# Products of seven merged in PSUM, the input's sums spread over the first tiles, and down's input rounded a pair sooner

## The chip, the cores and the metric

One core of one Trainium2 chip. The metric is the device time of one launch, in microseconds; the median of three runs of the kernel before is 2621.23 (2619.73 to 2622.73). TensorE's granted clock in the profiled execution is 0.994 of full speed.

## What is computed

The program is a hybrid network of 512 tokens by 1024 features in float32: a first block (Fourier mixer and state-space mixer), then two layers of

```python
h = h + 0.5 * rmsnorm_2(swiglu(rmsnorm_2(h, norm_g[0]), ffn1_gu, ffn1_down), norm_g[1])
... (in-projection, HGRN2, windowed attention, spatial gating, out-projection)
h = h + 0.5 * rmsnorm_2(swiglu(rmsnorm_2(h, norm_g[4]), ffn2_gu, ffn2_down), norm_g[5])
...
def swiglu(x, w_gu, w_down):
    gate, up = jnp.split(x @ w_gu, 2, axis=-1)
    return (jax.nn.silu(gate) * up) @ w_down
```

The change touches the `swiglu` alone, which runs four times: x is 1024 wide, gate and up are 2816 wide each (22 tiles of 128), and down brings it back to 1024.

## The kernel before, in words

Everything is held transposed: features on the 128 partitions, 512 tokens in the free dimension. A float32 product is made of three float32r products: every operand is cut into a high part and the rest (`whi`, `wlo` of the weights; `xhi`, `xlo` of the input; `act_hi`, `act_lo` of down's input), and TensorE computes hi*hi, hi*lo and lo*hi (lines 2161, 2162, 2171).

**Weights** come in units of eight 128x128 blocks, through a ring of three slots. SyncE loads a unit into `raw`; ScalarE rounds it to `whi` (line 606) once TensorE has done with the unit three before; GpSimd makes `wlo = raw - whi` in four pieces (line 495, in `low_part`) and counts up the semaphore `unit_split`, for which TensorE waits before the unit's first matmul.

**A gate/up stage** (`gu`) has 44 output tiles, as 22 pairs of gate and up; four such stages run, in layers 0 and 1. Its first four tiles (the leads, units 0 to 3) are computed together, each k as soon as the normed input's tile k is there; then tile 4 (unit 4), tile 5 and so on, one unit each. TensorE adds up the squares in bank 4 ahead of tile 4 (line 2249), and ScalarE makes `inv_rms` of it (lines 679, 682). Nothing of the input is scaled by it: VectorE multiplies each result by `inv_rms` when it takes it out of PSUM (lines 2026 and 2029).

**Thirteen of the 22 pairs** (`SUM_PAIRS`: 4, 5, 6, 8, 9, 10, 12, 13, 14, 16 to 19) use seven half-sized products for eight (`sum_pair`, lines 2190 to 2192). They need four sums and differences of the input's quarters (`x_sums`, VectorE, line 1958, then `x_sums_hi` by ScalarE, line 1137, and `x_sums_lo` by VectorE, line 1984, all before pair 4), and of each unit's weights (`w_sums` by GpSimd, `sum_part`; `w_sums_hi` ScalarE, line 617; `w_sums_lo` VectorE, line 1978; beside it `wlo` of the half unit, VectorE, line 1970). A product of seven lies in four banks, b to b+3, and VectorE merges it: lines 2003 and 2006 into `merged`, line 2011 into `tmp[0]` (gate), line 2014 into `tmp[2]` (up), lines 2019 and 2021 multiply both by `inv_rms`, ScalarE takes the silu in place (line 1161), and line 2041 multiplies the two into `act_raw` (the event `act_formed`). Pairs alternate between banks 4 to 7 and 0 to 3, so pair j+2 needs the banks of pair j.

**Down** takes `act_hi` (ScalarE, line 1143) and `act_lo` (VectorE, line 1991) of the 22 tiles, in order of k, 66 matmuls for each of its eight tiles.

All engines run in program order, with waits on semaphores that events (`done`, `after`) name; `bank_of=t` at an event says that it frees the banks of tile t. VectorE's order in a pair j is: `whole_low`, `sum_low`, the merging and scaling, then `act_formed`, then `whole_low` of the next unit.

Of the kernel before, what the change touches and what calls it, by code (L numbers as in the profile page):

```python
# [24 lines left out]
ALU = mybir.AluOpType  # L25
# [6 lines left out]
HALF = SEQ // 2  # L32
# [107 lines left out]
class Events:  # L140
# [16 lines left out]
    def done(self, name, *keys, bank_of=None):  # L157
        s = self.sem(name)
        self.n[name] += 1
        for key in keys:  # L160
            assert (name, key) not in self.values, (name, key)
            self.values[name, key] = self.n[name]
        if bank_of is not None:
            self.freed[bank_of] = (name, self.n[name])
        return s, 1

    def after(self, name, key):
        if self.counted is None:
            return self.sem(name), 1
        return self.sem(name), self.counted[0][name, key]  # L170
# [62 lines left out]
def build(nc, a, out, counted, stages):  # L233
# [4 lines left out]
    with ctx:  # L238
# [354 lines left out]
        def _(act):  # L593
# [528 lines left out]
            for layer in range(DEPTH):  # L1122
                for s in range(4):
# [8 lines left out]
                    high_parts(units_to(q) + SLOTS + 4)  # L1132
                    if s in (0, 2):
                        gu = ("gu", layer, s // 2)
                        for n in range(4):
                            act.wait_ge(*after("x_summed", (q, n)))
                            act.activation(x_sums_hi[:, n], x_sums[:, n], ACT.Copy).then_inc(*done("x_sum_high", (q, n)))

                        def act_highs(ks):

# [4 lines left out]
                        for j in range(FT):  # L1145
                            own = units_to(q) + 2 * j
                            high_parts(own + SLOTS + 1)
                            sum_highs(own + SLOTS)
                            if j in SUM_PAIRS:
                                act.wait_ge(*after("product", ("first_sum", q, j)))  # L1150
                                if j > SUM_PAIRS[0]:
                                    act.wait_ge(*after("merged", (q, SUM_PAIRS[SUM_PAIRS.index(j) - 1], 2)))
                                act.activation(merged[:, 0], bank[acc_of[first_tile[gu] + 2 * j]][:, 0:HALF], ACT.Copy)\
                                    .then_inc(*done("first_copied", (q, j)))
                            if j == FT - 1:
                                act_highs(range(8, 12))
                            tile_ready(gu, 2 * j + 1, KT)
                            high_parts(own + SLOTS + 2)
                            sum_highs(own + SLOTS + 1)
                            act.wait_ge(*after("gate_scaled", (q, j)))  # L1160
                            act.activation(tmp[0][:], tmp[0][:], ACT.Silu).then_inc(*done("silu", (q, j)))  # L1161
                            if j == FT - 3:
                                act_highs(range(4))
                            elif j == FT - 2:
                                act_highs(range(4, 8))
                        high_parts(units_to(q) + 2 * FT + SLOTS)
                        act_highs(range(12, FT))
                        y_out(("down", layer, s // 2), q, FT, y_over_x)
                    elif s == 1:

# [53 lines left out]
        def _(v):  # L1224
# [715 lines left out]
            for layer in range(DEPTH):  # L1940
                for s in range(4):
# [5 lines left out]
                        boundary(before, y, q, gains(before[0], 2 * before[1] + 1), gains(layer, 2 * s))  # L1947
                    if s == 1:
                        hgrn_clear(layer)
                    if s in (0, 2):  # L1950
                        x_parts = x_whole[:, :, :].rearrange("p (g i) (e t) -> p i e g t", i=2, e=2)
                        for n, (x_i, x_e, less) in enumerate(((0, 1, x_parts[:, 0, 0]), (1, 1, x_parts[:, 0, 1]),
                                                              (1, 1, x_sums[:, 0]), (1, 0, x_sums[:, 2]))):
                            if n == 0:
                                v.wait_ge(*after("x_whole", (q, KT - 1)))
                            elif n >= 2:
                                v.wait_ge(*after("x_summed", (q, (0, 2)[n - 2])))
                            v.tensor_tensor(x_sums[:, n], x_parts[:, x_i, x_e], less, ALU.subtract)\
                                .then_inc(*done("x_summed", (q, n)))
                    v.wait_ge(*after("inverse", ("pre", q)))  # L1960
                    if s in (0, 2):
                        gu = ("gu", layer, s // 2)
# [31 lines left out]
                        for j in range(FT):  # L1994
                            t = first_tile[gu] + 2 * j
                            b = acc_of[t]

                            whole_low(own + 2 * j + 3)
                            sum_low(own + 2 * j + 2)
                            if j in SUM_PAIRS:  # L2000
                                v.wait_ge(*after("product", (gu, 2 * j + 1)))
                                v.wait_ge(*after("first_copied", (q, j)))
                                v.tensor_tensor(merged[:, 5], merged[:, 0], bank[b + 2][:, 0:HALF], ALU.add)\
                                    .then_inc(*done("merged", (q, j, 0)))
                                v.wait_ge(*after("merged", (q, j, 0)))
# [8 lines left out]
                                v.tensor_tensor(tmp[2][:].rearrange("p (e t) -> p e t", e=2),  # L2014
                                                merged[:, 4].unsqueeze(1).broadcast_to([P, 2, HALF]),
                                                bank[b + 1].rearrange("p (e t) -> p e t", e=2), ALU.add)\
                                    .then_inc(*done("merged", (q, j, 3), bank_of=t + 1))
# [3 lines left out]
                                v.tensor_tensor(tmp[2][:], tmp[2][:], inv_rms[:], ALU.mult).then_inc(*done("up_scaled", (q, j)))  # L2021
                            else:
                                v.wait_ge(*after("product", (gu, 2 * j)))
                                if j:
                                    v.wait_ge(*after("act_formed", (q, j - 1)))
                                v.tensor_tensor(tmp[0][:], acc[b][:], inv_rms[:], ALU.mult)\  # L2026
                                    .then_inc(*done("gate_scaled", (q, j), bank_of=t))
# [16 lines left out]
                        act_lows(range(12, FT))  # L2044
# [898 lines left out]
```

## Time and profile before

| | us |
|---|---|
| median of three runs | 2621.23 |
| the profiled execution, its own time | 2622.12 |
| its span | 2620.3 |
| TensorE busy with matmuls | 2550.8 |
| VectorE busy | 1601.3 |
| GpSimd busy | 1556.9 |
| ScalarE busy | 1113.5 |

The profiled execution is 0.9 us above the median, and its span 1.8 us short of its own time. The columns of a group are: how many instructions, their busy time, the mean of one, and the idle time of the engine just ahead of them with what ended it. Ends of matmuls are modelled: of matmuls of 512 columns in a row each is 0.39 long, and the next starts 0.23 after it, so loss is read from starts.

### The profile page before, as it was taken

To read this page: it belongs to the slowest core of one execution; us is meant where nothing else is said; L and a number is where in the kernel's file an instruction comes from. 1 tells how busy PE (TensorE), PEld (TensorE's weight loads), DVE (VectorE), ACT (ScalarE), POOL (GpSimd) and SP (SyncE) were. 2 spreads that over 40 slices of the span, in tenths; PEclk is the share of its full clock that TensorE was granted. 3 is DMA by queue.
4 is the path that set the end of the run, shared out by engine and by line. 5 is a ranking of instruction groups with operands and counts; after the bars stand their busy time and mean duration, and the time that the engine had idled before them with its cause. 6 is when DMAs were issued, how large, how long until landed. Compare 5 with 4: busy or idle time off the path is not lost.

```text
span 2620.3 us, 37635 instructions
## 1 busy us (share of the span) xinstructions
PE 2550.8 (97%) x14236; PEld 2133.9 (81%) x14236; DVE 1601.3 (61%) x2181; ACT 1113.5 (42%) x1674; POOL 1556.9 (59%) x1736
## 2 busy tenths in 40 slices
PE   7999999999999999999999999999999999999997
PEld 3888777778998877778998887999887777999886
DVE  7888667537884067738884047777128656787125
ACT  6323323535444244555344246434334455434334
POOL 1334377548996544138996545998544325998543
PEclk9999999999999999999999999999999999999999
DMA  7212111222322322022322322233222102233222
GB/s 293 74 58 96 52 45 41 82 95 97 105 97 97 105 86 70 29 70 91 105 97 97 105 97 73 98 107 103 97 89 79 65 33 81 97 105 105 97 96 74
DMA packets 63843, 234.59 MB, mean 90 GB/s; under 512 B 7360, under 2 KB 8000, under 8 KB 63168
## 3 DMA queue, kind: packets, MB, share of 16 engines
q1 hardware_dynamic: 61616, 223.06, 24.9%
q10 hardware_dynamic: 2064, 9.26, 1.0%
q8 instruction: 113, 1.85, 0.3%
q14 instruction: 50, 0.41, 0.0%
HBM read 230.00 MB, written 2.10 MB: 89 GB/s over the span
## 4 chain that ended last, share of the span: by engine, by line
PE 73%; POOL 10%; DVE 8%; issue 6%; ACT 3%; DMA 1%; SPq 0%; POOLq 0%; ACTq 0%; DVEq 0%
PE banks L2171 13%; PE banks L2161 13%; PE banks L2162 13%; POOL wlo L495 6%; PE banks L2190 4%; PE banks L2192 4%; PE banks L2191 4%; PE banks L2593 2%; PE banks L2599 2%; PE banks L2594 2%; DVE banks L1261 1%; POOL w_sums L512 1%; PE banks L2289 1%; PE banks L2379 1%; POOL w_sums L509 1%
## 5 line engine op out<-in xcount | busy, mean ns | idle before, releaser
L495 POOL TENSOR_TENSOR wlo<-raw,whi 128x256 fp32r<-128x256 f32 x1168 | 943.3, 841 | 965.3 <-ACT whi L606 965.1
L606 ACT ACTIVATE whi<-raw 128x1024 fp32r<-128x1024 f32 (+1 forms) x396 | 394.0, 1000 | 424.8 <-PE banks L2171 284.5
L2161 PE MATMUL banks<-xhi,whi 128*128 128x512 f32 x1088 | 431.0, 396 | 13.3 <-DVE tmp L2026 11.1
L2162 PE MATMUL banks<-xhi,wlo 128*128 128x512 f32 x1088 | 425.7, 391 | 0.0
L2171 PE MATMUL banks<-xlo,whi 128*128 128x512 f32 x1120 | 411.0, 395 | 2.2 <-DVE xlo L1269 2.2
L1233 DVE TENSOR_TENSOR sq_sum<-sq_sum,tmp 128x512 f32<-128x512 f32 x52 | 37.2, 715 | 423.1 <-ACT tmp L638 423.1
L2171 PE MATMUL banks<-act_lo,whi 128*128 128x512 f32 x704 | 274.8, 390 | 0.4
L2161 PEld LDWEIGHTS banks<-xhi,whi 128*128 128x128 f32 x1088 | 205.5, 189 | 61.1 <-DVE tmp L2026 12.3
L2171 PEld LDWEIGHTS banks<-xlo,whi 128*128 128x128 f32 x1120 | 210.5, 189 | 51.2 <-issue 3.8
L2162 PEld LDWEIGHTS banks<-xhi,wlo 128*128 128x128 f32 x1088 | 205.5, 189 | 43.6 <-issue 1.9
L1978 DVE TENSOR_TENSOR w_sums_lo<-w_sums,w_sums_hi 128x1024 fp32r<-128x1024 f32 x104 | 164.3, 1580 | 83.2 <-ACT w_sums_hi L617 83.2
L2161 PE MATMUL banks<-act_hi,whi 128*128 128x512 f32 x512 | 199.7, 390 | 0.4
L2162 PE MATMUL banks<-act_hi,wlo 128*128 128x512 f32 x512 | 199.3, 389 | 0.0
L2190 PE MATMUL banks<-x_sums_hi,w_sums_hi 128*128 128x256 f32 x624 | 177.1, 284 | 1.6 <-DVE w_sums_lo L1978 1.6
L2192 PE MATMUL banks<-x_sums_lo,w_sums_hi 128*128 128x256 f32 x624 | 176.6, 283 | 0.0
L2191 PE MATMUL banks<-x_sums_hi,w_sums_lo 128*128 128x256 f32 x624 | 176.6, 283 | 0.0
L2171 PEld LDWEIGHTS banks<-act_lo,whi 128*128 128x128 f32 x704 | 132.1, 188 | 31.2 <-DVE act_lo L1991 3.8
L512 POOL TENSOR_TENSOR w_sums<-w_sums,raw 128x256 f32<-128x256 f32 x104 | 156.0, 1500 | 0.0
L617 ACT ACTIVATE w_sums_hi<-w_sums 128x1024 fp32r<-128x1024 f32 x104 | 109.9, 1056 | 60.8 <-POOL w_sums L515 60.6
L1970 DVE TENSOR_TENSOR wlo<-raw,whi 128x512 fp32r<-128x512 f32 x104 | 119.7, 1176 | 11.8 <-ACT whi L606 11.3
L1161 ACT ACTIVATE tmp<-tmp 128x512 f32<-128x512 f32 x88 | 55.3, 628 | 164.7 <-DVE tmp L2019 155.8
L2190 PEld LDWEIGHTS banks<-x_sums_hi,w_sums_hi 128*128 128x128 f32 x624 | 119.8, 192 | 2.6 <-DVE w_sums_lo L1978 2.6
(498 smaller groups left out, 6118.5 us busy)
## 6 DMA issues: line engine op xcount, KB each, us to landing
raw<-in_stream SPq DMA_DIRECT2D x396, 512.0 KB, 3.2
ada_raw<-in_stream SPq DMA_DIRECT2D x24, 512.0 KB, 7.3
h<-in_x ACTq DMA_DIRECT2D x2, 2048.0 KB, 9.1
out<-h SPq DMA_DIRECT2D x4, 512.0 KB, 2.6
ctx_raw<-in_ctx ACTq DMA_DIRECT2D x1, 1024.0 KB, 13.5
dft_t<-in_dft_t ACTq DMA_DIRECT2D x1, 1024.0 KB, 4.7
ple_raw<-in_ple ACTq DMA_DIRECT2D x2, 512.0 KB, 3.2
mixpar<-in_mixpar ACTq DMA_DIRECT2D x2, 384.0 KB, 3.8
```

The source lines that it names most:

```text
L495: piece = pool.tensor_tensor(wlo[:, i, s], raw[:, i, s], whi[:, i, s].bitcast(F32), ALU.subtract)
L512: pool.tensor_tensor(s[:, S2], s[:, S1], w[:, A11], ALU.subtract).then_inc(*done("w_added", (u, 2)))
L606: act.activation(whi[:, u % SLOTS, used], raw[:, u % SLOTS, used], ACT.Copy)\
L617: act.activation(w_sums_hi[:, u % SLOTS], w_sums[:, u % SLOTS], ACT.Copy).then_inc(*done("sum_high", u))
L1970: v.tensor_tensor(wlo[:, i, 0:4], raw[:, i, 0:4], whi[:, i, 0:4].bitcast(F32), ALU.subtract)\
L1978: v.tensor_tensor(w_sums_lo[:, i], w_sums[:, i], w_sums_hi[:, i].bitcast(F32), ALU.subtract)\
L2161: pe.matmul(acc[acc_of[t]][:], whi[:, u % SLOTS, i], x_h, start=(k == 0), stop=False, skip_group_check=split)
L2162: pe.matmul(acc[acc_of[t]][:], wlo[:, u % SLOTS, i], x_h, start=False, stop=False, skip_group_check=split)
L2171: mm = pe.matmul(acc[acc_of[t]][:], whi[:, u % SLOTS, i], x_l, start=False, stop=(k == k_tiles - 1), skip_group_check=leading and m < leads)
L2190: pe.matmul(dst, w_h, x_h, start=first and (half == 0 or bank_ is bank[b + 3]), stop=False, skip_group_check=True)
L2191: pe.matmul(dst, w_l, x_h, start=False, stop=False, skip_group_check=True)
L2192: return pe.matmul(dst, w_h, x_l, start=False, stop=last, skip_group_check=True)
```

## The change

1. **In PSUM.** The merged gate and up of a pair of seven are written back over banks b+2 and b+1 (not to `tmp[0]` and `tmp[2]`); the scalings read them there; silu writes into bank b+2 (in the plain pairs: bank b), and `act_formed` reads it there. So the gate tile's banks are free at `act_formed`, and the up tile's at `up_scaled`. The two last merges no longer wait for the `act_formed` of the pair before.
2. **Sums of the input.** Of the four `x_sums` only the first stays ahead of the stage's first scaling. The second follows the scalings of pair 0, the third and fourth those of pair 1; ScalarE rounds them after the silus of pairs 0 and 1; VectorE makes the four `x_sums_lo` at the head of pair 2.
3. **Down's input.** At pair 20 VectorE makes eight `act_lo` (before four), at pair 21 the next eight, and six after `act_formed` of the last pair (before ten). ScalarE's `act_hi` go four at pair 19, eight at pair 20, four and six at pair 21.

```diff
@@ scalar: gate/up @@
+                        def x_sum_highs(ns):
+                            for n in ns:
+                                act.wait_ge(*after("x_summed", (q, n)))
+                                act.activation(x_sums_hi[:, n], x_sums[:, n], ACT.Copy).then_inc(*done("x_sum_high", (q, n)))
...
-                                act_highs(range(8, 12))
+                                act_highs(range(12, 16))
...
-                            act.activation(tmp[0][:], tmp[0][:], ACT.Silu).then_inc(*done("silu", (q, j)))
+                            act.activation(bank[acc_of[first_tile[gu] + 2 * j] + 2 * (j in SUM_PAIRS)], tmp[0][:], ACT.Silu)\
+                                .then_inc(*done("silu", (q, j)))
...
-                                act_highs(range(4, 8))
+                                act_highs(range(4, 12))
+                            elif j < 2:
+                                x_sum_highs((2 * j, 2 * j + 1))
...
-                        act_highs(range(12, FT))
+                        act_highs(range(16, FT))
@@ vector: gate/up @@
                     if s in (0, 2):
...
+                        x_sum(0)
                     v.wait_ge(*after("inverse", ("pre", q)))
...
+                            if j == 2:
+                                for n in range(4):
+                                    x_sum_low(n)
...
-                                v.wait_ge(*after("act_formed", (q, j - 1)))
                                 v.wait_ge(*after("merged", (q, j, 1)))
-                                v.tensor_tensor(tmp[0][:].rearrange("p (e t) -> p e t", e=2), merged[:, 0:2],
-                                                banks[:, b:b + 3:2, HALF:], ALU.add)\
-                                    .then_inc(*done("merged", (q, j, 2), bank_of=t))
+                                v.tensor_tensor(bank[b + 2].rearrange("p (e t) -> p e t", e=2), merged[:, 0:2],
+                                                banks[:, b:b + 3:2, HALF:], ALU.add).then_inc(*done("merged", (q, j, 2)))
...
+                                v.wait_ge(*after("act_formed", (q, j - 1)))
                                 v.wait_ge(*after("merged", (q, j, 2)))
-                                v.tensor_tensor(tmp[0][:], tmp[0][:], inv_rms[:], ALU.mult).then_inc(*done("gate_scaled", (q, j)))
+                                v.tensor_tensor(tmp[0][:], bank[b + 2], inv_rms[:], ALU.mult).then_inc(*done("gate_scaled", (q, j)))
...
-                            if j < 2:
-                                x_sum_low(2 * j)
-                                x_sum_low(2 * j + 1)
-                            if j == FT - 2:
-                                act_lows(range(4))
+                            if j == 0:
+                                x_sum(1)
+                            elif j == 1:
+                                x_sum(2)
+                                x_sum(3)
+                            elif j == FT - 2:
+                                act_lows(range(8))
                             elif j == FT - 1:
-                                act_lows(range(4, 12))
+                                act_lows(range(8, 16))
...
-                            v.tensor_tensor(act_raw[:, j], tmp[0][:], tmp[2][:], ALU.mult)\
-                                .then_inc(*done("act_formed", (q, j)))
+                            v.tensor_tensor(act_raw[:, j], bank[b + 2 * (j in SUM_PAIRS)], tmp[2][:], ALU.mult)\
+                                .then_inc(*done("act_formed", (q, j), bank_of=t))
```

The orders of TensorE, GpSimd and SyncE are the same in both kernels. VectorE at the start of the second gate/up stage, before (`tmp_70` is `tmp[0]`, `tmp_72` is `tmp[2]`):

```order
L1233 TENSOR_TENSOR sq_sum<-sq_sum,banks 128x512
L1958 TENSOR_TENSOR x_sums<-x_whole 128x1024 x2
L1958 TENSOR_TENSOR x_sums<-x_whole,x_sums 128x1024 x2
L2026 TENSOR_TENSOR tmp_70<-banks,inv_rms 128x512
L2029 TENSOR_TENSOR tmp_72<-banks,inv_rms 128x512
L1984 TENSOR_TENSOR x_sums_lo<-x_sums,x_sums_hi 128x1024 x2
L2041 TENSOR_TENSOR act_raw<-tmp_70,tmp_72 128x512
```

and now:

```order
L1238 TENSOR_TENSOR sq_sum<-sq_sum,banks 128x512
L1965 TENSOR_TENSOR x_sums<-x_whole 128x1024
L2039 TENSOR_TENSOR tmp_70<-banks,inv_rms 128x512
L2041 TENSOR_TENSOR tmp_72<-banks,inv_rms 128x512
L1965 TENSOR_TENSOR x_sums<-x_whole 128x1024
L2055 TENSOR_TENSOR act_raw<-banks,tmp_72 128x512
L2039 TENSOR_TENSOR tmp_70<-banks,inv_rms 128x512
L2041 TENSOR_TENSOR tmp_72<-banks,inv_rms 128x512
L1965 TENSOR_TENSOR x_sums<-x_whole,x_sums 128x1024 x2
L2055 TENSOR_TENSOR act_raw<-banks,tmp_72 128x512
L1994 TENSOR_TENSOR x_sums_lo<-x_sums,x_sums_hi 128x1024 x4
```

Three of the four sums moved behind scalings, and all four low parts behind the second pair. ScalarE at the same place, now (before, `x_sums_hi` x4 stood ahead of the first silu):

```order
L1163 ACTIVATE banks<-tmp_70 128x512
L1139 ACTIVATE x_sums_hi<-x_sums 128x1024 x2
L1163 ACTIVATE banks<-tmp_70 128x512
L1139 ACTIVATE x_sums_hi<-x_sums 128x1024 x2
```

The silus moved ahead of the roundings, and write to PSUM. VectorE at the last two pairs of a stage, before:

```order
L1991 TENSOR_TENSOR act_lo<-act_raw,act_hi 128x512 x8
L2041 TENSOR_TENSOR act_raw<-tmp_70,tmp_72 128x512
L1991 TENSOR_TENSOR act_lo<-act_raw,act_hi 128x512 x4
L1991 TENSOR_TENSOR act_lo<-act_raw,act_hi_late 128x512 x6
```

and now:

```order
L2001 TENSOR_TENSOR act_lo<-act_raw,act_hi 128x512 x8
L2055 TENSOR_TENSOR act_raw<-banks,tmp_72 128x512
L2001 TENSOR_TENSOR act_lo<-act_raw,act_hi_late 128x512 x6
```

The eight of the last pair are now tiles 8 to 15 (before 4 to 11), and six stand behind the last `act_raw` where ten stood.

## Rows read from the trace of the kernel before

**Rows 1.** The page: the span, and its part 1, busy time of each engine.
```profile
span 2620.3 us, 37635 instructions
...
PE 2550.8 (97%) x14236; PEld 2133.9 (81%) x14236; DVE 1601.3 (61%) x2181; ACT 1113.5 (42%) x1674; POOL 1556.9 (59%) x1736
```
**Rows 2.** Waits of TensorE: who was waited for, us in total, times, longest us.
```profile
PE banks L2161 <- DVE tmp L2026: 11.1, 3, 3.7
...
PE banks L2190 <- DVE w_sums_lo L1978: 1.6, 5, 0.3
```
**Rows 3.** Timeline of TensorE, second gate/up stage: start us, us, operation, idle before.
```profile
1190.87 1.49 PE L2171 MATMUL banks<-xlo,whi 128*128 128x512 f32 x4
1196.06 0.47 PE L2161 MATMUL banks<-xhi,whi 128*128 128x512 f32 x1 [3.70 <-DVE tmp L2026]
```
**Rows 4.** Timeline of GpSimd, 1189.5 to 1195.8 and 1399.6 to 1405.
```profile
1189.59 6.33 POOL L495 TENSOR_TENSOR wlo<-raw,whi 128x256 fp32r<-128x256 f32 x4 [5.46 <-ACT whi L606]
...
1400.39 2.84 POOL L495 TENSOR_TENSOR wlo<-raw,whi 128x256 fp32r<-128x256 f32 x4 [0.70 <-ACT whi L606]
```
**Rows 5.** Timeline of VectorE from 1189.2 to 1195.9.
```profile
1189.10 2.89 DVE L1958 TENSOR_TENSOR x_sums<-x_whole 128x1024 f32<-128x1024 f32 x2
1191.91 3.42 DVE L1958 TENSOR_TENSOR x_sums<-x_whole,x_sums 128x1024 f32<-128x1024 f32 x2
1195.25 0.68 DVE L2026 TENSOR_TENSOR tmp<-banks,inv_rms 128x512 f32<-128x512 f32 x1
```
**Rows 6.** Timeline of ScalarE around the same place.
```profile
1191.47 0.69 ACT L679 ACTIVATE inv_rms<-banks,small 128x512 f32<-128x512 f32 x1 [1.02 <-PE banks L2249]
1192.19 0.63 ACT L682 ACTIVATE inv_rms<-inv_rms 128x512 f32<-128x512 f32 x1
...
1201.96 1.05 ACT L606 ACTIVATE whi<-raw 128x1024 fp32r<-128x1024 f32 x1
```
**Rows 7.** Timeline of GpSimd and TensorE, the same place of the first gate/up stage.
```profile
600.13 5.99 POOL L495 TENSOR_TENSOR wlo<-raw,whi 128x256 fp32r<-128x256 f32 x4 [2.36 <-ACT whi L606]
...
606.26 0.47 PE L2161 MATMUL banks<-xhi,whi 128*128 128x512 f32 x1
```
**Rows 8.** Groups by line and shape on VectorE: xcount | busy us, mean ns.
```profile
L1984 DVE TENSOR_TENSOR x_sums_lo<-x_sums,x_sums_hi 128x1024 fp32r<-128x1024 f32 x16 | 24.5, 1569 | 0.6 <-ACT x_sums_hi L1137 0.6
L2011 DVE TENSOR_TENSOR tmp<-merged,banks 128x512 f32<-128x512 f32 x52 | 35.3, 678 | 1.7
L1261 DVE SCALAR_TENSOR_TENSOR banks<-y_over_x,par,banks 128x512 f32<-128x512 f32 x28 | 21.0, 748 | 0.1
L2019 DVE TENSOR_TENSOR tmp<-tmp,inv_rms 128x512 f32<-128x512 f32 x52 | 40.5, 779 | 0.0
L2021 DVE TENSOR_TENSOR tmp<-tmp,inv_rms 128x512 f32<-128x512 f32 x52 | 55.1, 1059 | 0.0
L2041 DVE TENSOR_TENSOR act_raw<-tmp,tmp 128x512 f32<-128x512 f32 x88 | 81.6, 928 | 9.2 <-ACT tmp L1161 8.0
```
**Rows 9.** TensorE: first matmul of pairs 17, 18, 19, 20, of down's tiles 0, 1.
```profile
1351.43 0.28 PE L2190 MATMUL banks<-xhi,whi 128*128 128x256 f32 x1
1361.51 0.28 PE L2190 MATMUL banks<-xhi,whi 128*128 128x256 f32 x1
1371.90 0.36 PE L2190 MATMUL banks<-xhi,whi 128*128 128x256 f32 x1
1382.64 0.40 PE L2161 MATMUL banks<-xhi,whi 128*128 128x512 f32 x1
1404.43 0.39 PE L2161 MATMUL banks<-act_hi,whi 128*128 128x512 f32 x1
1420.12 0.39 PE L2161 MATMUL banks<-act_hi,whi 128*128 128x512 f32 x1
```
**Rows 10.** VectorE at the end of the same stage.
```profile
1380.96 0.69 DVE L2041 TENSOR_TENSOR act_raw<-tmp,tmp 128x512 f32<-128x512 f32 x1 [0.17 <-ACT tmp L1161]
...
1405.24 7.09 DVE L1991 TENSOR_TENSOR act_lo<-act_raw,act_hi 128x512 fp32r<-128x512 f32 x8
```

More of the change, by code:

```diff
@@ L1134, in _ @@
                         gu = ("gu", layer, s // 2)
-                        for n in range(4):
-                            act.wait_ge(*after("x_summed", (q, n)))
-                            act.activation(x_sums_hi[:, n], x_sums[:, n], ACT.Copy).then_inc(*done("x_sum_high", (q, n)))
+                        def x_sum_highs(ns):
+                            for n in ns:
+                                act.wait_ge(*after("x_summed", (q, n)))
+                                act.activation(x_sums_hi[:, n], x_sums[:, n], ACT.Copy).then_inc(*done("x_sum_high", (q, n)))
                         def act_highs(ks):
@@ L1949, in _, with x_sum @@
                         hgrn_clear(layer)
-                    if s in (0, 2):
[L1951 to L1959, printed above, removed]
+                    x_parts = x_whole[:, :, :].rearrange("p (g i) (e t) -> p i e g t", i=2, e=2)
+                    x_terms = ((0, 1, x_parts[:, 0, 0]), (1, 1, x_parts[:, 0, 1]), (1, 1, x_sums[:, 0]), (1, 0, x_sums[:, 2]))
+                    def x_sum(n):
+                        x_i, x_e, less = x_terms[n]
+                        if n == 0:
+                            v.wait_ge(*after("x_whole", (q, KT - 1)))
+                        elif n >= 2:
+                            v.wait_ge(*after("x_summed", (q, (0, 2)[n - 2])))
+                        v.tensor_tensor(x_sums[:, n], x_parts[:, x_i, x_e], less, ALU.subtract)\
+                            .then_inc(*done("x_summed", (q, n)))
+                    if s in (0, 2):
+                        x_sum(0)
                     v.wait_ge(*after("inverse", ("pre", q)))
@@ L2008, in _ @@
                                 sum_low(own + 2 * j + 3)
-                                v.wait_ge(*after("act_formed", (q, j - 1)))
                                 v.wait_ge(*after("merged", (q, j, 1)))
-                                v.tensor_tensor(tmp[0][:].rearrange("p (e t) -> p e t", e=2), merged[:, 0:2],
-                                                banks[:, b:b + 3:2, HALF:], ALU.add)\
-                                    .then_inc(*done("merged", (q, j, 2), bank_of=t))
-                                v.tensor_tensor(tmp[2][:].rearrange("p (e t) -> p e t", e=2),
+                                v.tensor_tensor(bank[b + 2].rearrange("p (e t) -> p e t", e=2), merged[:, 0:2],
+                                                banks[:, b:b + 3:2, HALF:], ALU.add).then_inc(*done("merged", (q, j, 2)))
+                                v.tensor_tensor(bank[b + 1].rearrange("p (e t) -> p e t", e=2),
                                                 merged[:, 4].unsqueeze(1).broadcast_to([P, 2, HALF]),
                                                 bank[b + 1].rearrange("p (e t) -> p e t", e=2), ALU.add)\
-                                    .then_inc(*done("merged", (q, j, 3), bank_of=t + 1))
+                                    .then_inc(*done("merged", (q, j, 3)))
+                                v.wait_ge(*after("act_formed", (q, j - 1)))
                                 v.wait_ge(*after("merged", (q, j, 2)))
-                                v.tensor_tensor(tmp[0][:], tmp[0][:], inv_rms[:], ALU.mult).then_inc(*done("gate_scaled", (q, j)))
+                                v.tensor_tensor(tmp[0][:], bank[b + 2], inv_rms[:], ALU.mult).then_inc(*done("gate_scaled", (q, j)))
                                 v.wait_ge(*after("merged", (q, j, 3)))
-                                v.tensor_tensor(tmp[2][:], tmp[2][:], inv_rms[:], ALU.mult).then_inc(*done("up_scaled", (q, j)))
+                                v.tensor_tensor(tmp[2][:], bank[b + 1], inv_rms[:], ALU.mult)\
+                                    .then_inc(*done("up_scaled", (q, j), bank_of=t + 1))
                             else:
@@ L2025, in _ @@
                                     v.wait_ge(*after("act_formed", (q, j - 1)))
-                                v.tensor_tensor(tmp[0][:], acc[b][:], inv_rms[:], ALU.mult)\
-                                    .then_inc(*done("gate_scaled", (q, j), bank_of=t))
+                                v.tensor_tensor(tmp[0][:], acc[b][:], inv_rms[:], ALU.mult).then_inc(*done("gate_scaled", (q, j)))
                                 v.wait_ge(*after("product", (gu, 2 * j + 1)))
@@ L2031, in _ @@
                                 sum_low(own + 2 * j + 3)
-                            if j < 2:
-                                x_sum_low(2 * j)
-                                x_sum_low(2 * j + 1)
-                            if j == FT - 2:
-                                act_lows(range(4))
+                            if j == 0:
[5 more added lines that the diff above has]
+                                act_lows(range(8))
                             elif j == FT - 1:
-                                act_lows(range(4, 12))
+                                act_lows(range(8, 16))
                             v.wait_ge(*after("up_scaled", (q, j)))
                             v.wait_ge(*after("silu", (q, j)))
-                            v.tensor_tensor(act_raw[:, j], tmp[0][:], tmp[2][:], ALU.mult)\
-                                .then_inc(*done("act_formed", (q, j)))
+                            v.tensor_tensor(act_raw[:, j], bank[b + 2 * (j in SUM_PAIRS)], tmp[2][:], ALU.mult)\
+                                .then_inc(*done("act_formed", (q, j), bank_of=t))
                             whole_low(own + 2 * j + 4)
-                        act_lows(range(12, FT))
+                        act_lows(range(16, FT))
                         for m in range(KT):
```

## The prediction

> **What bounds the kernel now.** I read the page first [rows 1]: TensorE is busy for 2550.8 of 2620.3 us, so 69.5 us of its idle time are all that a change can win that leaves its work alone, and this one does: its order is the same. So I went to the waits of TensorE [rows 2] and looked for those that lie in a gate/up stage or behind it in down. The largest is three waits of line 2161, 11.1 us together, put down to VectorE's line 2026, the scaling of pair 0. The timeline shows one of them [rows 3]: four matmuls from 1190.87, 1.49 us long, then 3.70 us of nothing before tile 4 starts at 1196.06. The other two are the same place of the third and fourth stage.
>
> The name in the row has to be checked, since a wait for several semaphores is put down to the one that came last. Line 2026 ended at 1195.93 [rows 5]. But it does not free tile 4's bank; what tile 4 needs is the end of the logarithm in bank 4, at 1192.16 [rows 6], and its unit of weights from GpSimd, whose four pieces ran from 1189.59 to 1195.92 [rows 4]. The unit is what held it; line 2026 ended beside it by chance. And those four pieces took 6.33 us, where four of the same pieces take 2.84 in a stretch where VectorE does next to nothing [rows 4]. Over the slow ones VectorE ran the four `x_sums`, each with both operands in SBUF, without a pause from 1189.10 to 1195.33 [rows 5]. So operations of VectorE with two SBUF inputs hold up GpSimd (a piece takes about 1.7 us, not 0.7), and the other way round: the same shape costs VectorE 0.68 with an input in PSUM (line 2011) and 0.78 to 1.06 with both in SBUF (lines 2019, 2021, 2041) [rows 8].
>
> The rest of what can be won is at the end of each stage. From its pairs' starts [rows 9], pair 17 took 10.08 us, pair 18 10.39, pair 19 10.74: the last two lose 0.31 and 0.66. The second of these is the wait for `w_sums_lo`, of which there are five [rows 2]: four here, and one in pair 6 of the first stage (half a microsecond with what the pipe hides). Plain pairs 20 and 21 took 21.79 for 96 matmuls, 0.227 each; 66 would take 14.98, but down's tile 0 took 15.69: 0.71 lost. There TensorE catches up with `act_lo`: eight run from 1405.24 to 1412.33 [rows 10], and TensorE, in tile 0 since 1404.43, asks for one every 0.68 us.
>
> **The change, part by part.**
>
> *Sums spread out.* In stages 2 to 4 only the first `x_sums` is left over GpSimd's unit. Its first piece ends at about 1190.9 as it does now (half of the 2.89 us of the first pair of sums, 1189.10 to 1190.55, lies over it). Then VectorE idles until `inv_rms` is there, at 1192.82 [rows 6], so three pieces follow at 0.71: 1193.0. TensorE starts tile 4 0.14 later, as it does now (1195.92, 1196.06): 1193.14, and not 1196.06. That is 2.92 us, three times: **8.8**. The logarithm (1192.16) is no longer far behind as the next bound. In the first stage nothing is won: GpSimd's unit ended at 606.12 there too, but TensorE came only then, and started at 606.26 [rows 7]; this stage is not among the three waits.
>
> What is moved comes back later, before pair 4 needs it at 1193.1 + 4 x 5.45 = 1214.9. VectorE: scalings of pair 0 to 1194.1, second sum to 1195.6, `act_raw`, scalings of pair 1 to 1197.6, third and fourth sum to 1201.0, four `x_sums_lo` at 1.57 [rows 8] to about 1207.5. ScalarE is held by the roundings of the sums until 1201.5, so `whi` of unit 7 comes at 1201.5 and not when TensorE lets go of the slot (1198.6); now it comes at 1201.96 [rows 6]. GpSimd then makes unit 7 under the `x_sums_lo`: at 0.7 to 1.7 a piece it ends between 1206 and 1209.4, and TensorE wants it at 1209.5. Pair 4's first unit follows with five operations, by 1214. So in stages 2 to 4 this fits by a hair; in the first stage TensorE doesn't wait for GpSimd as long [rows 7], is further ahead of VectorE, and some tenths may be lost. I set 0.4 a stage, **1.6 back**; the bounds are 0 (all fits) and 2 a stage (both units under full contention).
>
> *In PSUM.* Per pair of seven, lines 2019 and 2021 get an input in PSUM, and in all pairs line 2041. By line 2011, with the same shape, each costs 0.68, so VectorE saves 0.10 + 0.38 + 0.25 us a pair [rows 8], and GpSimd loses its collisions with them. Writing PSUM has no row of the same operation; the nearest is line 1261, which reads and writes PSUM, at 0.75 with three inputs [rows 8]; so a merge costs 0.68 to 0.75, and I take 0.68. In most of the stage this hides under TensorE. It counts where TensorE waits for VectorE's queue: in pairs 18 and 19 the chain of line 2021, `act_raw`, two `wlo` and `w_sums_lo` is shorter by half a microsecond or more, against 0.31 and 0.66 lost. Bounds 0 and 0.97 a stage; I take 0.8. The wait in pair 6 of the first stage (0.5) goes too.
>
> *Down's input.* With tiles 8 to 15 made at pair 21, where 4 to 11 are made now, `act_lo` stands four tiles ahead of TensorE: tile 12, last to be waited for, is there before `act_raw` of pair 21. So the 0.71 goes; bounds 0.3 and 0.71, taken 0.7. The eight at pair 20 lie beside plain pairs, where VectorE idles. Together 1.5 a stage, four times, and 0.5: **6.5**.
>
> *Banks held longer.* The gate banks come free at `act_formed`, not at the merge. Pair j+2 needs them. The closest is pair 18: `act_raw` ended at 1381.65 [rows 10], pair 20 starts at 1382.64 [rows 9]: 0.99 to spare. It costs nothing as long as that chain doesn't grow by a microsecond.
>
> **The sum.** 8.8 + 6.5 - 1.6 = 13.7 us off the profiled execution's 2622.1, and as much off the median of 2621.2: **2607.5 us**.
>
> At this place a rule speaks against the change. The rows show no penalty for PSUM: 0.68 with an input there, 0.78 and more without. The Trainium skill, in "VectorE: DVE Perf Modes", section on the TRN2 errata, gives VectorE a fixed cost of 120 cycles with a PSUM source against 58 with an SBUF source, some 65 ns. By it, as an estimate, three operations of the tail's chain would each take 0.065 us more, 0.2 a stage would be missing from the 0.8, and the time would be 2608.3.
>
> **The rivals.**
>
> *It is given back at pairs 3 and 4* (12%). TensorE reaches unit 7 and pair 4 three microseconds sooner, while GpSimd's work under `x_sums_lo` is the same. For it: the slack of under 1 us above, and ScalarE late for unit 7. Against: the collisions with `act_raw` go, and GpSimd idled nowhere in that stretch before. At 1.5 to 2 us a stage for 0.4, it gives 2607.5 + 6 = 2613.
>
> *The contention is not what slows GpSimd* (5%). Then the 3.70 us stay, and only `act_lo`'s new order pays, 0.7 four times: 2618.4, within 0.2%. Against it stand 6.33 and 2.84 us for the same four pieces.
>
> *Banks come free too late: slower* (4%). If operations inside PSUM, or two engines' turns at it, lengthen the chain from the merge to `act_formed`, TensorE waits at the start of the pairs after the second of each run of sevens, pairs 7, 11, 15, 19 and 20 of each stage, 20 places with 1.0 to 1.4 us to spare. At 1.2 us for 0.68 in the five operations the chain grows by 2.6, each place loses 1.3, in all 26 to 28: 2635. It turns the sign when the chain grows by about 1.9. Line 1261, at 0.75, speaks against it.
>
> **How the numbers follow.** The forecast has 78%, the rivals 12, 5 and 4, other mishaps 1. Its own bounds: all losses named gone and nothing given back is 8.8 + 4 x 1.68 + 0.5 = 16.0, 2605.2, and with a little more from down's tile 1, whose unit GpSimd makes beside the `act_lo`, 2603.5. The other end takes in the first rival: 2614.5. No change means within 0.2% (5.2 us), about what a measurement of this kernel can tell: only the second rival lies there. Faster 91%, same 5%, slower 4%.
>
> **What the profile would show.** Right: the waits of line 2161 for a scaling shrink from 3.7 to under 0.9; GpSimd's four pieces there take about 3.4 us, not 6.33; the scaling groups and `act_raw` stand at 0.68 to 0.70; pair 19 is near 10.1 and down's tile 0 near 15.0. Wrong: TensorE waits for `unit_split` at tile 7 or for `w_sums_lo` in pair 4 (first rival); a wait for `act_raw` at the start of a pair (third); pieces at 1.7 us with VectorE idle (second).

## The result and the profile after

The changed kernel takes 2597.5 us (2597.0 to 2598.4, four runs) where the one before takes 2620.5 (2618.9 to 2622.7): ratio 0.9913, 95% interval 0.9901 to 0.9926. That is 23 us less where 13.7 were forecast, and below the range, which ended at 2603.5. A second set of runs gave 0.9913 again (0.9900 to 0.9927).

Waits of TensorE in the changed kernel (line 2175 is what line 2161 was, line 2204 what line 2190 was; no wait of line 2204 is in the list any more, though 0.25 us of the 0.52 that pair 6 of the first stage lost is still lost between starts):

```profile
PE banks L2175 <- POOL wlo L495: 2.3, 3, 0.8
```

The start of the second gate/up stage in timelines of TensorE and VectorE, and GpSimd's four pieces as one group (xcount | busy us, mean ns | idle before). TensorE:

```profile
1185.42 1.49 PE L2185 MATMUL banks<-xlo,whi 128*128 128x512 f32 x4
1187.64 0.47 PE L2175 MATMUL banks<-xhi,whi 128*128 128x512 f32 x1 [0.73 <-POOL wlo L495]
```

VectorE from 1183 us on; one sum stands ahead of the scaling, two behind it:

```profile
1183.62 1.22 DVE L1965 TENSOR_TENSOR x_sums<-x_whole 128x1024 f32<-128x1024 f32 x1
1187.40 0.69 DVE L2039 TENSOR_TENSOR tmp<-banks,inv_rms 128x512 f32<-128x512 f32 x1 [2.57 <-ACT inv_rms L682]
...
1192.34 3.10 DVE L1965 TENSOR_TENSOR x_sums<-x_whole,x_sums 128x1024 f32<-128x1024 f32 x2
1195.36 0.68 DVE L2055 TENSOR_TENSOR act_raw<-banks,tmp 128x512 f32<-128x512 f32 x1
1195.96 5.70 DVE L1994 TENSOR_TENSOR x_sums_lo<-x_sums,x_sums_hi 128x1024 fp32r<-128x1024 f32 x4
```

GpSimd's group of the unit:

```profile
L495 POOL TENSOR_TENSOR wlo<-raw,whi 128x256 fp32r<-128x256 f32 x4 | 3.4, 880 | 5.5 <-ACT whi L606 5.5
```

The four pieces take 3.4 us for 6.33 [rows 4], the gap is 0.73 for 3.70 [rows 3], and VectorE idles for 2.57 us in front of the scaling that the row before had named as the cause. `x_sums_lo` ends at 1201.66, and nothing of TensorE waits for it or for GpSimd behind it.

The groups of VectorE that moved to PSUM, in answer to [rows 8]:

```profile
L2055 DVE TENSOR_TENSOR act_raw<-banks,tmp 128x512 f32<-128x512 f32 x88 | 60.5, 687 | 9.4 <-ACT banks L1163 1.5
L2023 DVE TENSOR_TENSOR banks<-merged,banks 128x512 f32<-128x512 f32 x52 | 35.7, 686 | 0.6
L2025 DVE TENSOR_TENSOR banks<-merged,banks 128x512 f32<-128x512 f32 x52 | 35.6, 684 | 0.0
L2031 DVE TENSOR_TENSOR tmp<-banks,inv_rms 128x512 f32<-128x512 f32 x52 | 35.3, 679 | 0.0
L2033 DVE TENSOR_TENSOR tmp<-banks,inv_rms 128x512 f32<-128x512 f32 x52 | 35.1, 676 | 0.0
```

And the starts of pairs 17, 18, 19, 20 and of down's tiles 0 and 1, in answer to [rows 9]:

```profile
1343.01 0.28 PE L2204 MATMUL banks<-xhi,whi 128*128 128x256 f32 x1
...
1353.09 0.28 PE L2204 MATMUL banks<-xhi,whi 128*128 128x256 f32 x1
...
1363.17 0.28 PE L2204 MATMUL banks<-xhi,whi 128*128 128x256 f32 x1
...
1373.25 0.40 PE L2175 MATMUL banks<-xhi,whi 128*128 128x512 f32 x1
...
1395.04 0.39 PE L2175 MATMUL banks<-act_hi,whi 128*128 128x512 f32 x1
...
1410.00 0.39 PE L2175 MATMUL banks<-act_hi,whi 128*128 128x512 f32 x1
```

Pairs 17, 18 and 19 take 10.08 us each, down's tile 0 takes 14.96. Nothing is lost there now.

**Where the rest came from.** The matmuls of the two profiles come in the same order, so they can be compared number by number, and the places where their distance grows are the gains: 2.9 us at tile 4 of stages 2, 3 and 4 (8.8), 0.97 a stage at pairs 18 and 19, 0.69 in down's tile 0, 0.43 at the start of its tile 1, 0.27 in pair 6 of the first stage (8.6 together). And, behind the gaps, a term that the forecast had not: in the third stage of the kernel before TensorE ran slowly on the far side of the gap.

```profile
1618.63 0.63 PE L2162 MATMUL banks<-xhi,wlo 128*128 128x512 f32 x1
1619.06 0.63 PE L2171 MATMUL banks<-xlo,whi 128*128 128x512 f32 x1
1619.49 0.63 PE L2161 MATMUL banks<-xhi,whi 128*128 128x512 f32 x1
```

These start 0.43 us apart, where 0.23 is usual. The columns of the next rows are the stretch, its length, busy us (and instructions) of TensorE, its weight loads, VectorE, ScalarE and GpSimd, and the granted clock. Kernel before, then the changed one at the same place:

```profile
1618.50:1624.00 5.50, 5.50 (x14) 4.24 (x14) 5.16 (x7) 3.57 (x5) 5.50 (x6) 0.50 0.27 95
```
```profile
1605.00:1610.00 5.00, 5.00 (x24) 4.10 (x23) 4.59 (x6) 4.51 (x6) 5.00 (x7) 1.00 0.44 140
```

The granted clock was at its lower level, 1.2 GHz of 2.4, over the 14 matmuls of the first of these stretches. It cost 2.9 us there and 1.6 in the fourth stage, and nothing in the second, the one stage I had looked at. Of the rest of the 25.1 us between these two profiles, 2.7 lie in the first 56 us of the program, where the same lower clock came twice before and not after; in the runs below it comes there 0, 1 or 2 times in any kernel, and no part of the change is to be seen in it. Another 0.5 us lies between there and the first gate/up stage.

### The profile page after: what moved, and what is told of

Read it like the earlier page. It is cut to its first block, busy times and chain, and to the rows that moved or that the text cites. A ratio compares the mean times of both kernels' runs of the same rounds, so it can differ in the third digit from the quotient of the medians.

```text
span 2595.2 us, 37635 instructions
## 1 busy us (share of the span) xinstructions
PE 2538.1 (98%) x14236; PEld 2129.0 (82%) x14236; DVE 1509.1 (58%) x2181; ACT 1111.1 (43%) x1674; POOL 1496.5 (58%) x1736
## 4 chain that ended last, share of the span: by engine, by line
PE 49%; issue 25%; POOL 21%; DVE 3%; ACT 1%; DMA 1%; POOLq 0%; SPq 0%; ACTq 0%; DVEq 0%
POOL wlo L495 18%; PE banks L2185 6%; PE banks L2175 6%; PE banks L2176 6%; PE banks L2204 5%; PE banks L2206 5%; PE banks L2205 5%; PE banks L2607 2%; PE banks L2613 2%; PE banks L2608 2%; POOL w_sums L512 1%; PE banks L2727 1%; PE banks L2676 1%; PE banks L2678 1%; PE banks L2677 1%
## 5 line engine op out<-in xcount | busy, mean ns | idle before, releaser
L495 POOL TENSOR_TENSOR wlo<-raw,whi 128x256 fp32r<-128x256 f32 x1168 | 921.1, 823 | 978.0 <-ACT whi L606 977.8
L1988 DVE TENSOR_TENSOR w_sums_lo<-w_sums,w_sums_hi 128x1024 fp32r<-128x1024 f32 x104 | 151.8, 1459 | 108.6 <-ACT w_sums_hi L617 108.6
L512 POOL TENSOR_TENSOR w_sums<-w_sums,raw 128x256 f32<-128x256 f32 x104 | 139.8, 1344 | 0.0
L509 POOL TENSOR_TENSOR w_sums<-raw 128x256 f32<-128x256 f32 x104 | 97.1, 933 | 51.0 <-ACT whi L606 51.0
L1163 ACT ACTIVATE banks<-tmp 128x512 f32<-128x512 f32 x88 | 52.4, 596 | 160.5 <-DVE tmp L2031 150.1
```

Source lines behind the costliest of these rows:

```text
L495: piece = pool.tensor_tensor(wlo[:, i, s], raw[:, i, s], whi[:, i, s].bitcast(F32), ALU.subtract)
L509: pool.tensor_tensor(s[:, S1], w[:, A22], w[:, A21], ALU.add).then_inc(*done("w_added", (u, 1)))
L512: pool.tensor_tensor(s[:, S2], s[:, S1], w[:, A11], ALU.subtract).then_inc(*done("w_added", (u, 2)))
L1988: v.tensor_tensor(w_sums_lo[:, i], w_sums[:, i], w_sums_hi[:, i].bitcast(F32), ALU.subtract)\
```

## The experiments

Each was timed beside the kernel before, whose median was 2621.1, 2621.3 and 2620.3 us in the three sets; what is compared with the changed kernel is compared with its 2597.5. A range in brackets behind a time is the lowest and the highest run.

**The kernel before, once more.**

> The kernel before, once more, for a second profile of it. In the first, TensorE's granted clock fell to 0.5 behind the 3.70 us gap in the third and fourth gate/up stage and not in the second, and twice in the first 56 us; in the changed kernel it did so at neither place. Theory A (the gap opens the way to the lower clock, by chance each time): the 3.7 us gaps are there three times at the same length, followed by 0 to 3 stretches of the lower clock, not always those of the first profile; ratio to before 0.999 to 1.001. Theory B (chance in one profile, nothing to do with the gaps): the lower clock turns up at other places, in the middle of busy stretches too.

2620.0 us, ratio 0.9997 (0.9988 to 1.0006). Its gaps are the same, and the lower clock now comes in the second stage too:

```profile
1196.00:1204.00 8.00, 8.00 (x25) 6.25 (x25) 7.68 (x8) 3.64 (x5) 8.00 (x8) 0.67 0.40 133
```

This is what Theory A expects. Of Theory B one thing is so: the lower clock comes while TensorE has work away from these gaps too, in the first 60 us and at about 300 us; inside the four gate/up stages it comes behind the gaps alone.

**The three parts alone.** The edits are the parts 2, 1 and 3 of the change, each on the kernel before: `x_sum(1)` to `x_sum(3)`, `x_sum_highs` and `x_sum_low` in their new places;

```diff
-                                v.tensor_tensor(tmp[0][:], tmp[0][:], inv_rms[:], ALU.mult).then_inc(*done("gate_scaled", (q, j)))
+                                v.tensor_tensor(tmp[0][:], bank[b + 2], inv_rms[:], ALU.mult).then_inc(*done("gate_scaled", (q, j)))
```

and what goes with it; and the bounds of `act_highs` and `act_lows`.

> Only the sums of the input spread out; merging in SBUF and down's input as before. Theory A (GpSimd's unit under the four x_sums made the gap, and the gap made the lower clock): gap 3.70 to 0.8 us in stages 2 to 4, no lower clock there, 8.8 us and 3 to 5 us more: 2620.5 to 2607.5 (2606 to 2609.5). Theory B (the clock has no part): 8.8 alone, 2611.7. Rival of the prediction (given back at pairs 3 and 4): a wait for unit_split or w_sums_lo there of 0.5 to 2 us a stage, 2610 to 2615. The losses at pairs 18, 19 and down's tile 0 (about 2 us a stage) stay.

2613.2 us, 0.9971 (0.9960 to 0.9983): 7.9 less, not 13. The gap fell to 0.8 and the lower clock behind it was gone, as expected, but about half was given back at a place where I had not looked for it, the start of pair 6 (the end of pair 5, as the expectations further down have it):

```profile
PE banks L2204 <- DVE wlo L1979: 4.1, 5, 1.1
...
PE banks L2204 <- DVE w_sums_lo L1987: 2.7, 8, 0.4
```
```profile
1235.21 0.36 PE L2204 MATMUL banks<-xhi,whi 128*128 128x256 f32 x1 [1.05 <-DVE wlo L1979]
```

TensorE waits there for VectorE's `wlo` of the pair's first unit, then for its `w_sums_lo`: 1.9 us a stage in stages 2 to 4 from the starts, and 1.6 in the first, where 0.5 was lost before. This is the first rival of the prediction, two pairs later than it said.

> Only the merging, scaling, silu and product in PSUM, with the later release of the banks. Theory A: the 3.70 us gaps and their lower clock stay; pairs 18 and 19 lose nothing (0.9 a stage), pair 6 of the first stage nothing (0.4), down's tile 1 perhaps 0.3 less; together 4 to 5 us: 2616 (2615 to 2617). act_lo's waits in down's tile 0 (0.6 a stage) stay. Rival (banks free too late): waits for act_raw at pair starts, over 2621. Rival (only the lows' order repaired the tail): pairs 18 and 19 still at 10.39 and 10.74, 2620.

2616.0 us, 0.9981 (0.9972 to 0.9990). As expected: pairs 18, 19 and 6 lose nothing, the gaps stay, and their wait now carries its right name. The scaling of pair 0 still ends 0.13 us ahead of tile 4's start, but in this kernel it frees no bank (`bank_of` has moved to `act_formed`), and the gap is as long as before:

```profile
PE banks L2161 <- POOL wlo L495: 11.0, 3, 3.7
```
```profile
1191.91 0.68 DVE L2027 TENSOR_TENSOR tmp<-banks,inv_rms 128x512 f32<-128x512 f32 x1
```
```profile
1192.72 0.77 PE L2161 MATMUL banks<-xhi,whi 128*128 128x512 f32 x1 [3.69 <-POOL wlo L495]
```

> Only down's input rounded a pair sooner. Theory A: down's tile 0 at 15.0 us for 15.69, and tile 1 perhaps 0.4 shorter, as GpSimd's unit there runs beside fewer act_lo; 2.8 to 4.4 us: 2617 (2616 to 2618). Pairs 18 and 19 stay at 10.39 and 10.74, the gaps at 3.70. Rival (eight lows at pair 20 hold act_raw, and the loss moves there): no gain, 2620 to 2621.

2615.7 us, 0.9983 (0.9974 to 0.9992), a little better than the expected 2616 to 2618; tile 0 and the start of tile 1 are repaired, 1.1 us a stage in the trace.

Alone the parts bring 7.9, 5.1 and 5.4 us, 18.4 in all; together they bring 23. Each of these is uncertain by 2.4 to 3 us, so the 4.6 us of difference rest on the traces: the wait at pair 6, with which the sums alone pay, is not there when the merging is in PSUM. The next runs test this by leaving one part out.

**All but one part.**

> The changed kernel with down's input rounded as before (four, eight and ten). Theory A: what the merging in SBUF lost in the run with the sums alone (waits for wlo and w_sums_lo in pair 5, 1.7 us a stage, and pairs 18 and 19, 0.9 a stage) is gone, and only down's tile 0 (0.6 a stage) and perhaps tile 1 (0.4) lose: 2597.5 + 2.5 to 4.2, 2601 (2600 to 2602). Theory B (the low parts' order repaired pair 5 or 18 and 19 in some way): 2605 and over.

2601.5 us (2600.1 to 2603.6), 4 more than the changed kernel: as expected, the waits of down's tiles 0 and 1 alone are back.

> The changed kernel with merging, scaling, silu and product in SBUF as before; sums spread and down's input a pair sooner. Theory A (it is the operations with two SBUF inputs that the earlier start of TensorE cannot bear): the waits of the sums alone come back, line 2204 for wlo and w_sums_lo in pair 5 of each stage (1.75 us) and in pairs 18 and 19 (0.9): 2597.5 + 4 x 2.6 = 2608 (2606.5 to 2609.5). Theory B (the parts add up: the merging in PSUM is worth the 5.1 us that it brings alone): 2602.6.

2610.4 us (2607.2 to 2610.6), 13 more than the changed kernel, and 8 more than additive parts would give. The wait at pair 6 is back in full, 1.05 us in the row of the second stage as above, and so is the loss at pairs 18 and 19, 0.97 a stage, as Theory A expects.

**Only `act_raw` in SBUF.** The banks come free at the gate's scaling again:

```diff
-act.activation(bank[acc_of[first_tile[gu] + 2 * j] + 2 * (j in SUM_PAIRS)], tmp[0][:], ACT.Silu)
+act.activation(tmp[0][:], tmp[0][:], ACT.Silu)
...
-v.tensor_tensor(act_raw[:, j], bank[b + 2 * (j in SUM_PAIRS)], tmp[2][:], ALU.mult)
+v.tensor_tensor(act_raw[:, j], tmp[0][:], tmp[2][:], ALU.mult)
```

> The changed kernel with silu written to tmp[0] again and act_raw made of two SBUF operands, the gate banks free at gate_scaled; merging and scaling stay in PSUM. Theory A: act_raw takes 0.8 to 0.95 again and holds GpSimd up once a pair; a part of the loss at pair 5 or at pairs 18 and 19 comes back, 0.3 to 0.8 a stage: 2599 (2597.5 to 2601). Theory B (the banks held until act_formed cost something in the changed kernel): faster than 2597.

2602.3 us (2600.2 to 2604.1), 4.8 more, beyond what I had expected. `act_raw` takes 0.95 us a time, and TensorE waits at pair 6 of every stage, 1.5 us in the first (0.25 in the changed kernel) and 0.9 in the others:

```profile
L2055 DVE TENSOR_TENSOR act_raw<-tmp,tmp 128x512 f32<-128x512 f32 x88 | 83.9, 953 | 11.2 <-ACT tmp L1163 11.2
```
```profile
PE banks L2204 <- DVE w_sums_lo L1988: 1.4, 4, 0.4
PE banks L2204 <- DVE wlo L1980: 0.7, 1, 0.7
```

Giving the banks back sooner gained nothing that could be seen. This run can't price the holding alone, as `act_raw` changed with it; but in the changed kernel's own trace no pair from 7 on starts late, and `act_formed` comes 1.0 us or more ahead of every start from pair 4 on that needs its banks.

**How many sums go ahead.** Two, in the changed kernel:

```diff
                         x_sum(0)
+                        x_sum(1)
```

> The changed kernel, with the second sum back ahead of the first scaling. VectorE is done with it 0.3 to 0.7 us before inv_rms comes, so no scaling is later. Theory A (operations of VectorE with two SBUF inputs hold up GpSimd's unit): the four pieces take 4.4 to 5.2 us and not 3.4, tile 4's gap is 1.7 to 2.4 us and not 0.75, three times: 3 to 5 us more than the changed kernel's 2597.5, 2601.5, and more if the lower clock comes back behind some gap. Theory B (tile 4 waits for VectorE's line 2026, as the row of the kernel before says): nothing changes, 2597.5.

2600.6 us (2598.9 to 2603.5), 3.1 more. The two sums take 2.89 us and VectorE still waits for `inv_rms`, so no scaling is late; yet TensorE's gap is 1.76:

```profile
1183.48 2.89 DVE L1965 TENSOR_TENSOR x_sums<-x_whole 128x1024 f32<-128x1024 f32 x2
1187.22 0.69 DVE L2040 TENSOR_TENSOR tmp<-banks,inv_rms 128x512 f32<-128x512 f32 x1 [0.85 <-ACT inv_rms L682]
```
```profile
1188.49 0.47 PE L2174 MATMUL banks<-xhi,whi 128*128 128x512 f32 x1 [1.76 <-POOL wlo L495]
```

One sum more over the unit, one microsecond more of gap, in three stages. That settles it: tile 4 waits for GpSimd's unit, and VectorE's operation with two SBUF inputs is what holds the unit up. No lower clock came behind these gaps.

None ahead:

```diff
-                        x_sum(0)
                     v.wait_ge(*after("inverse", ("pre", q)))
...
                             if j == 0:
+                                x_sum(0)
                                 x_sum(1)
```

> The changed kernel, with the first sum behind the scalings of pair 0 too. Theory A: GpSimd's first piece is free of VectorE, the unit ends at 2.9 us, and the gap of 0.75 falls to about 0.2, where the logarithm holds it; 1.5 us less if the chain of sums behind still fits: 2596. It has about 1 us to spare at unit 7 in the changed kernel, and the sum costs 1.2 to 1.4, so up to 0.5 a stage may be lost there again, in the first stage too: 2595.5 to 2599.

2600.2 us (2598.0 to 2601.6), 2.7 more, outside what I expected. The gap at tile 4 did fall to 0.15 (0.31 between starts), but the sum came back at tile 7, in all four stages:

```profile
1207.41 0.47 PE L2174 MATMUL banks<-xhi,whi 128*128 128x512 f32 x1 [0.58 <-POOL wlo L495]
```

So the place that the prediction called a fit by a hair is one: GpSimd's unit 7 has less than one sum to spare, and the changed kernel stands on the right side.

**The gap filled.** The kernel before, with four float32 matmuls of a constant, which the trace shows as eight, so that TensorE is at work through most of its wait:

```diff
                             if stage[0] == "gu" and m == LEADS:
+                                for _ in range(4 if stage[1:] != (0, 0) else 0):
+                                    pe.matmul(bank[5], ones, table[:, 0:SEQ], start=True, stop=True, skip_group_check=True)
                                 pe.wait_ge(*after("log", ("pre", (stage[1], 2 * stage[2]))))
```

> The kernel before, with four float32 matmuls of a constant (into bank 5, which tile 5 overwrites) in TensorE's queue ahead of tile 4 in stages 2 to 4, so that TensorE works through most of the 3.86 us between the last lead and tile 4. The four take about 0.86 each, 3.4 in all; tile 4 still starts when GpSimd's unit is there. Theory A (the idle time lets the granted clock fall behind it): no stretch of 0.5 behind the gap, and 3 x 1.7 to 2.0 us less: 2621 to 2615.5 (2614.5 to 2617). Theory B (the lower clock is owed to something else, the work ahead of it): it stays, 2620 to 2622.

2615.8 us, 0.9982 (0.9973 to 0.9991), 5.5 less, with tile 4 waiting for GpSimd as before:

```profile
1189.27 1.49 PE L2173 MATMUL banks<-xlo,whi 128*128 128x512 f32 x4
1190.60 3.59 PE L2154 MATMUL banks<-table 128*128 128x512 f32 x8
1194.44 0.47 PE L2163 MATMUL banks<-xhi,whi 128*128 128x512 f32 x1 [0.25 <-POOL wlo L495]
```
```profile
1194.40:1202.00 7.60, 7.55 (x33) 6.29 (x34) 7.25 (x8) 5.05 (x6) 7.60 (x7) 1.00 0.37 127
```

The granted clock stays at 1.00 behind all three. Useless work saves 5.5 us (2.4 to 7.1 by the interval) with the wait for GpSimd unchanged: this is the price of the lower clock.

The profiles tell the same. From the start of tile 4 to the start of tile 6, less 10.90 us:

| idle ahead of tile 4, between starts | kernels | cases | time lost in tiles 4 and 5 |
|---|---|---|---|
| 3.83 to 3.88 | before (twice), psum_only, lows_only | 12 | 0.1 once, 1.4 to 1.7 nine times, 2.8 and 3.0 |
| 0.05 to 1.92 | the nine others with no filling, the changed kernel twice | 27 | 0.1 or less, always |

The twelve add up to 20.9 us; less the 0.1 that the others show too, 5.0 for each execution.

**The changed kernel once more, and one that beats it.** The second profile:

> The changed kernel once more, for a second profile. Theory A: gaps of 0.73 to 0.78 us ahead of tile 4 in stages 2 to 4 and no stretch of the lower clock behind them; at the program's start the lower clock may come or not, as in the runs of the kernel before, 1.7 us each time; 2597.5 (2596 to 2599).

2597.3 us, as expected; one stretch of the lower clock in the first 60 us, where the first profile had none.

What is left is 0.75 us ahead of tile 4. ScalarE idles for 1.4 us ahead of the last input tile, and can round unit 4 there:

```diff
                         high_parts(units_to(q) + SLOTS + 1)
+                    if k == 7 and q[1] in (0, 2):
+                        high_parts(units_to(q) + SLOTS + 2)
```

> The changed kernel, with ScalarE rounding unit 4 of a gate/up stage one input tile sooner, in the 1.4 us in which it waits for the last tile of h. GpSimd then makes unit 4's low part from about 3 us sooner, before the sums. Theory A: the gap ahead of tile 4 falls from 0.75 to about 0.2, where the logarithm holds it, and GpSimd stays ahead in the pairs behind: 1.6 us less, 2596 (2594.5 to 2597.5). If the rounding holds up the last tile's high part, up to 0.5 a stage is lost in the leads: 2597.5.

2595.3 us (2594.6 to 2596.4) beside 2597.3 (2596.9 to 2598.3): ratio to the kernel before 0.9906 (0.9891 to 0.9921). GpSimd starts the unit 3.5 us sooner, and the idle time ahead of tile 4 is gone:

```profile
1180.60 11.46 POOL L495 TENSOR_TENSOR wlo<-raw,whi 128x256 fp32r<-128x256 f32 x12 [2.21 <-ACT whi L606]
```
```profile
1185.24 1.49 PE L2187 MATMUL banks<-xlo,whi 128*128 128x512 f32 x4
1186.64 0.47 PE L2177 MATMUL banks<-xhi,whi 128*128 128x512 f32 x1
```

## Why the prediction was wrong in size

**Right: what the wait was.** The row blamed line 2026; the prediction said GpSimd's unit, held up by the sums. The gap fell by 2.97, and two_ahead shows the mechanism by itself. The 8.8 us came in at 8.8.

**Missing: the clock.** The sum had no term for what the gap does behind itself. It is 5.0 us by the twelve cases and 5.5 by the filled gap. The trace of before showed it at 1618 and 2212; I read the gap of the second stage alone, and took the other two to be the same, where pair 2 of the third stage was 3 us longer.

**Mis-sized: the end of each stage.** 6.5 us were put down, 8.6 came. Pairs 18 and 19 gave all of their 0.97 a stage where 0.8 was taken, down's tile 0 gave the 0.7 that was taken, and pair 6 of the first stage half of its 0.5; the start of tile 1 (0.43 a stage, GpSimd's unit beside the `act_lo`) was named but left out of the sum. The kernel before shows there how far such a delay can go: beside six `act_lo` in a row, which kept their 0.68 each, one of GpSimd's pieces took 3.50 us.

```profile
1415.26 3.70 DVE L1991 TENSOR_TENSOR act_lo<-act_raw,act_hi_late 128x512 fp32r<-128x512 f32 x6
```
```profile
1416.06 5.60 POOL L495 TENSOR_TENSOR wlo<-raw,whi 128x256 fp32r<-128x256 f32 x4 [5.48 <-ACT whi L606]
```

**Mis-sized: what comes back.** 1.6 us were put down, nothing came back: no wait at tile 7 or pair 4 in any stage. The mechanism exists, though. It bites at pair 6 when VectorE's operations stay in SBUF (sums_only, sums_lows), and at tile 7 when one sum more is moved (none_ahead). I priced the parts one by one and gave the PSUM part credit only for the end of the stage, while it is also what lets the first part keep its gain: 4 to 5 us of interaction.

With these, 8.8 + 8.6 + 5.0 = 22.4, of 23.0 measured. The remaining 0.6 is within what the medians vary.

**Held: the banks.** The second of each run of sevens had 1.0 to 1.4 us to spare before and has 1.0 to 2.1 now; what is to spare grew at pairs 11, 15 and 19, and the least is 1.02 us, at pair 20. The rival that was slower didn't come near. **The rule on PSUM's fixed cost** (the Trainium skill, "VectorE: DVE Perf Modes", section on the TRN2 errata: 120 cycles against 58) would make an operation with an input in PSUM some 65 ns longer than one with its inputs in SBUF. Here they take 0.676 to 0.687 us with an input in PSUM and the output there or in SBUF, and the same shape takes 0.68 to 0.69 with both inputs in SBUF when GpSimd is idle, as at pair 18 of the kernel before:

```profile
1380.11 0.68 DVE L2021 TENSOR_TENSOR tmp<-tmp,inv_rms 128x512 f32<-128x512 f32 x1
1380.96 0.69 DVE L2041 TENSOR_TENSOR act_raw<-tmp,tmp 128x512 f32<-128x512 f32 x1 [0.17 <-ACT tmp L1161]
```

So for these operations the measurement decides against the difference. What the trace does agree with is the rule of the Trainium skill, "SBUF — State Buffer", section "Who interferes with whom": an operation of VectorE with two SBUF inputs contends with a GpSimd operation that reads SBUF, one with a single SBUF input doesn't. In the kernel before, GpSimd's pieces took about 1.7 us beside the `x_sums` and 0.75 beside operations with one SBUF input, where 0.74 is what they take alone.

## What to carry to other kernels

When a wait has several semaphores, check what each of them carried before believing the name in the row: here two ended within 10 ns, and the one named had no part in it. Where VectorE and GpSimd share the work of preparing operands, an operand in PSUM is worth more than its own time, as it frees the other engine (with the whole change VectorE's busy time fell from 1601.3 to 1509.1 us, GpSimd's from 1556.9 to 1496.5); and a gain at the head of a stage only lasts if the preparation behind it has the same microseconds to give. Look at every instance of a gap, not at one: the clock behind it differs.

## What was not expected of the hardware

After an idle time of 3.85 us between starts, TensorE's granted clock went to its lower level in 11 of 12 cases, at 1.4 to 3.0 us each; after 1.92 us or less it did in none of 27, the work ahead of it being the same. The same kernel's second stage had it in one profile and not in the other. In the program's first 60 us it came back 0 to 2 times, whatever the kernel.

The length of the idle time alone doesn't decide it. At about 300 us of the program 13 of the 14 profiles show the lower clock behind an idle time of 1.4 us that follows a few small matmuls; here the kernel before, a line of TensorE and a row of the stretch behind it:

```profile
299.47 0.50 PE L2161 MATMUL banks<-four_hi,whi 128*128 128x512 f32 x1 [1.44 <-ACT dt_tok L1105]
```
```profile
300.00:303.50 3.50, 3.50 (x10) 2.68 (x10) 3.40 (x6) 1.58 (x2) 1.31 (x2) 0.53 0.00 0
```

What sets the two kinds of place apart is not shown by any run here.
